# Column sums of two adaLN groups on TensorE, later system scaling, paired norms, later table loads, three banks for the last own blocks

## The diff under test

Five things. (1) scale1 and shift1 are summed on TensorE: `c_k`, broadcast to 32 columns, is the stationary operand, a quarter of the w_ada rows (256 columns) the moving one, and the four quarters go to four groups of 32 partitions; VectorE copies the result and two transposes turn each row into columns. Of the first two products the second runs two steps behind the first and waits for its own weights alone. On GpSimd the taps are copied ahead of the low part. (2) Two dense eighths are put behind the query norms and `SOLVE_WAIT` goes from 14 to 18, so that six more stand ahead of the scaling of the systems. (3) The query norms take two columns per matmul, and they and the first query step wait for three keys in place of four. (4) The tables are loaded when both corners are done, and `recur` loads own weights 8 blocks ahead, not 14. (5) From the last chunk's read on, own blocks rotate over three banks, two of them `ps_kv`.

```diff
@@ project_a @@
+    EARLY_N, FIRST_LAG = 3, 2
+    ROWS, QUARTER = 2, D // 4
+    row_sb = acc[:, 0, 0:ROWS * QUARTER].rearrange("p (j n) -> p j n", j=ROWS)
+    ps_row = ph.ps("row", [P, ROWS, QUARTER])
+    ps_turn = ps[0][:, 0:ROWS * QUARTER].rearrange("p (j n) -> p j n", j=ROWS)
...
@@ load_a @@
-            if no >= A_SLOTS:
-                sp.wait_ge(acc_done, no - A_SLOTS + 1)
+            if ROWS * KD > no - A_SLOTS >= 0:
+                sp.wait_ge(row_done, no - A_SLOTS + 1)
+            elif no >= A_SLOTS:
+                sp.wait_ge(acc_done, no - A_SLOTS - ROWS * KD + 1)
@@ ScalarE @@
-            if k == KD - 3:
-                split(0)
-            if k == KD - 2:
+        split(0)
+        for k in range(KD):
+            if k == 1:
                 split(1)
-        for k in range(KD):
@@ GpSimd, low(n) @@
-            ins = pool.tensor_tensor(w_lo[:, s], raw[:, s, 0:KD * P].rearrange("p (k m) -> p k m", k=KD),
-                                     as_f32(w_hi[:, s]), ALU.subtract)
             if n < N:
-                ins = pool.tensor_copy(taps[:, n], raw[:, s, KD * P:BLK])
-            ins.then_inc(lo_done, 1)
+                pool.tensor_copy(taps[:, n], raw[:, s, KD * P:BLK])
+            pool.tensor_tensor(w_lo[:, s], raw[:, s, 0:KD * P].rearrange("p (k m) -> p k m", k=KD),
+                               as_f32(w_hi[:, s]), ALU.subtract).then_inc(lo_done, 1)
@@ VectorE @@
-        for k in range(KD):
-            if k == 4:
-                ...
-            condition(0, k)
-        normalise(0)
-        normalise(1)
+        dve.wait_ge(std_done, 1)
+        ...
+        def row(j):
+            dve.wait_ge(row_done, KD * (j + 1))
+            dve.tensor_copy(row_sb[:, j], ps_row[:, j]).then_inc(row_copied, 1)
+        def add_bias(j):
+            dve.wait_ge(turned, j + 1)
+            at = slice(GROUPS[j] * KD, (GROUPS[j] + 1) * KD)
+            by_block = "p (q h) -> p q h"
+            cols = ps_turn[:, j].rearrange("p (h q x) -> p q h x", h=2, q=4)[:, :, :, 0]
+            dve.tensor_tensor(g.mod[:, at].rearrange(by_block, h=2), cols,
+                              g.small["b_ada"][:, at].rearrange(by_block, h=2), ALU.add).then_inc(step, 1)
+        for k in range(EARLY_N):
+            normalise(k)
+        row(0)
         dve.wait_ge(ld_small, 16 * 4)
+        add_bias(0)
...
-        for k in range(KD):
-            condition(1, k)
-            if k < 4:
-                normalise(k + 2)
-        normalise(KD - 2)
-        normalise(KD - 1)
-        dve.wait_ge(mod_done, 2)
+        for k in range(EARLY_N, KD):
+            normalise(k)
+        row(1)
+        add_bias(1)
@@ TensorE, product(*blocks) @@
+            for step_k in range(KD + FIRST_LAG * (len(blocks) - 1)):
                 for n in blocks:
+                    k = step_k - FIRST_LAG * (n - blocks[0])
+                    if not 0 <= k < KD:
+                        continue
+                    if n < 2 and k == 0:
+                        pe.wait_ge(lo_done, n + 1)
+                    if n == 0:
+                        pe.wait_ge(hl_done, k + 1)
...
+        def rows(j, ks):
+            for k in ks:
+                no = j * KD + k
+                pe.wait_ge(ld_a[no % A_SLOTS], 16 * (no // A_SLOTS + 1))
+                c_k = g.c_act[:, k:k + 1].to_broadcast([P, P // 4])
+                for q in range(4):
+                    mm = pe.matmul(ps_row[q * 32:(q + 1) * 32, j], c_k, wa[:, no % A_SLOTS, q * QUARTER:(q + 1) * QUARTER],
+                                   start=k == 0, stop=k == KD - 1, skip_group_check=True)
+                mm.then_inc(row_done, 1)
+        def turn(j):
+            pe.wait_ge(row_copied, j + 1)
+            for h in range(2):
+                cols = slice(h * P, (h + 1) * P)
+                mm = pe.transpose(ps_turn[:, j, cols], row_sb[:, j, cols], g.const[:, C_IDENT:C_IDENT + P])
+            mm.then_inc(turned, 1)
...
+        pe.wait_ge(c_done, 1)
+        rows(0, range(4))
         pe.wait_ge(diag_done, 1)
...
-        columns(0)
+        rows(0, range(4, KD))
+        turn(0)
...
-        columns(1)
+        rows(1, range(KD))
+        turn(1)
         product(0, 1)
@@ prepare_order, prepare @@
-SOLVE_WAIT = 14
+SOLVE_WAIT = 18
     side("query_norms")
+    dense(2)
                     sp.wait_ge(solve_step, SOLVED)
+                    sp.wait_ge(corner_done, 2)
...
-                pe.wait_ge(keys_done, PAIRS)
+                pe.wait_ge(keys_done, PAIRS - 1)
...
-                        for par in range(2):
-                            r, col = divmod(2 * b + par, PAIRS)
-                            one, to = C_ONES64 + par * CHUNK, i * PAIRS + col
-                            mm = pe.matmul(ps_c[r * DK:(r + 1) * DK, to:to + 1], q_sq[:, b, place:place + CHUNK],
-                                           g.const[:, one:one + 1], start=True, stop=True)
+                        r, col = divmod(2 * b, PAIRS)
+                        one, to = C_ONES64 + CHUNK - 1, i * PAIRS + col
+                        mm = pe.matmul(ps_c[r * DK:(r + 1) * DK, to:to + 2], q_sq[:, b, place:place + CHUNK],
+                                       g.const[:, one:one + 2], start=True, stop=True)
...
-                pe.wait_ge(*((q_step, b) if b else (keys_done, PAIRS)))
+                pe.wait_ge(*((q_step, b) if b else (keys_done, PAIRS - 1)))
@@ recur @@
-AHEAD_W = 14
+AHEAD_W = 8
...
+    FIRST_SINGLE = sum(s[0] == "own" and s[2] == 1 for s in ORDER[:ORDER.index(("query", WANTED))])
+    FIRST_TRIPLE = sum(s[0] == "own" and s[2] == 0 for s in ORDER[:ORDER.index(("read", CHUNKS - 1))])
+    def own_bank_no(i):
+        if i < FIRST_SINGLE:
+            return i % 2
+        return (0, 2, 3)[(i - FIRST_TRIPLE + 1) % 3] if i >= FIRST_TRIPLE else 0
     def own_bank(i):
-        return ps_own[i % 2 if i < FIRST_SINGLE else 0]
+        return (ps_own + ps_kv)[own_bank_no(i)]
     def own_bank_free(i):
-        return i - 1 if i < FIRST_SINGLE else i
+        return max([0] + [j + 1 for j in range(i) if own_bank_no(j) == own_bank_no(i)])
```

More of the change, by code:

```diff
@@ L117, in project_a @@
     st = ph.sems("st", 2)
+    row_done, row_copied, turned = (ph.sem(n) for n in ("row_done", "row_copied", "turned"))
     c_done, acc_done, eps_set = (ph.sem(n) for n in ("c_done", "acc_done", "eps_set"))
@@ L268, in condition @@
             if k == 0:
-                if j >= 2:
-                    dve.wait_ge(mod_done, j - 1)
+                if j >= ROWS + 2:
+                    dve.wait_ge(mod_done, j - ROWS - 1)
                 ins = dve.tensor_scalar(dst, piece, c_k, None, ALU.mult)
             else:
-                dve.wait_ge(acc_done, no)
+                dve.wait_ge(acc_done, no - ROWS * KD)
                 ins = dve.scalar_tensor_tensor(dst, piece, c_k, dst, ALU.mult, ALU.add)
@@ L306, in _ @@
             dve.tensor_tensor(rstd[:], rstd[:] if k >= 2 else sq[:, 0], sq[:, k % 2], ALU.add).then_inc(sum_done, 1)
-        dve.wait_ge(c_done, 1)
-        for k in range(KD):
-            if k == 4:
[L310 to L315, removed]
-            condition(0, k)
-        normalise(0)
-        normalise(1)
+        dve.wait_ge(std_done, 1)
+        dve.reciprocal(rstd_tok[:], std_tok[:]).then_inc(rtok_done, 1)
+        dve.wait_ge(rtok_done, 1)
+        dve.tensor_tensor(hf[:, 0].rearrange("p (t n) -> p t n", t=TILES),
+                          g.const[:, C_IDENT:C_IDENT + P].unsqueeze(1).to_broadcast([P, TILES, P]),
+                          rstd_tok[:].unsqueeze(2).to_broadcast([P, TILES, P]), ALU.mult).then_inc(diag_done, 1)
+        def row(j):
[11 more added lines that the diff above has]
+        row(0)
         dve.wait_ge(ld_small, 16 * 4)
-        dve.wait_ge(mod_done, 1)
-        dve.tensor_tensor(g.mod[:, KD:2 * KD], ps_mod[:, KD:2 * KD], g.small["b_ada"][:, KD:2 * KD], ALU.add).then_inc(step, 1)
+        add_bias(0)
         dve.wait_ge(step, 1)
@@ L324, in _ @@
                                  ALU.add, ALU.mult).then_inc(step, 1)
-        for k in range(KD):
-            condition(1, k)
-            if k < 4:
-                normalise(k + 2)
-        normalise(KD - 2)
-        normalise(KD - 1)
-        dve.wait_ge(mod_done, 2)
-        dve.tensor_tensor(g.mod[:, 0:KD], ps_mod[:, 0:KD], g.small["b_ada"][:, 0:KD], ALU.add).then_inc(step, 1)
+        for k in range(EARLY_N, KD):
+            normalise(k)
+        row(1)
+        add_bias(1)
         dve.wait_ge(step, 3)
@@ L346, in _ @@
                 condition(*next(later))
-        dve.wait_ge(mod_done, 5)
+        dve.wait_ge(mod_done, len(GROUPS) - ROWS)
         dve.tensor_tensor(g.mod[:, 2 * KD:5 * KD], ps_mod[:, 2 * KD:5 * KD], g.small["b_ada"][:, 2 * KD:5 * KD], ALU.add)\
@@ L358, in product @@
         def product(*blocks):
[L360 to L366, removed]
-                for n in blocks:
+            if blocks[0] >= 2:
+                pe.wait_ge(lo_done, blocks[0] + 1)
+                pe.wait_ge(out_done, blocks[0] - 1)
```

(10 more changed lines are left out.)

## The computation

```python
mod = (silu(c) @ w_ada + b_ada)            # 6 groups of 1024: shift1, scale1, gate1, shift2, scale2, gate2
h = rmsnorm(x, norm1_w) * (1 + scale1) + shift1
proj = h @ w_in                            # attention q/k/v, DeltaNet q/k/v, z, decay, beta, gates
o_a = stick_breaking_attention(sb_q, sb_k, sb_v)
# gated DeltaNet: conv + silu, L2 norms, per chunk T = inv(eye + L), then the recurrence over 16 chunks
o_b = rmsnorm(gated_delta_rule(dq, dk, dv, g, beta), dn_norm_w) * silu(z)
x = x + gate1 * ((gate_a * (o_a @ w_proj_sb) + gate_b * (o_b @ w_proj_dn)) @ w_out)
x = x + gate2 * conv_swiglu(rmsnorm(x, norm2_w) * (1 + scale2) + shift2)
return rmsnorm(x, final_norm_w)
```

## Where the time went without the edit

| what | value |
|---|---|
| time, median of 3 runs | 783.4 us (782.41 to 784.47) |
| profiled execution, its own time | 783.92 us |
| its span on core 2, the slowest | 782.6 us |
| spans of all cores | 767.0 to 782.6 us |
| mean granted clock, core 2 and core 3 (767.0 us) | 0.908 and 0.947 |
| PE, DVE, ACT, POOL busy | 85%, 49%, 32%, 14% |

### Its profile

The page is one execution under the profiler, slowest core; times in us unless marked ns, Lnnn a source line. Parts: engine busy times, 40 slices in busy tenths (PEclk is TensorE's granted clock), DMA queues, the critical chain, the costliest instruction groups (busy, mean ns, idle before and its releaser), DMA issues. The chain is left out here.

```text
span 782.6 us, 13514 instructions; the slowest of 8 cores (767.0 to 782.6 us)
## 1 busy us (share of the span) xinstructions
PE 667.7 (85%) x5570; PEld 560.0 (72%) x5575; DVE 382.8 (49%) x627; ACT 254.0 (32%) x462; POOL 108.1 (14%) x81
## 2 busy tenths in 40 slices
PE   0627898988899679898998999888999969999994
PEld 0416687967667567776887888773468969999994
DVE  3799757537635799950000334324554465444201
ACT  5235323355453244433211122543342012333101
POOL 0021212443121412111211000002331000000000
PEclk9857999889899979999999999996599998999998
DMA  8993576112848736665612988826202699888400
GB/s 262 287 333 133 160 223 209 55 45 84 227 103 226 243 108 198 178 178 188 269 41 97 321 284 264 317 108 238 84 1 62 232 326 346 298 279 273 159 2 27
DMA packets 74783, 146.19 MB, mean 187 GB/s; under 512 B 20897, under 2 KB 40545, under 8 KB 74594
## 3 DMA queue, kind: packets, MB, share of 16 engines
q1 hardware_dynamic: 74722, 145.33, 57.3%
HBM read 123.74 MB, written 21.04 MB: 185 GB/s over the span
## 5 line engine op out<-in xcount | busy, mean ns | idle before, releaser
L1074 PE MATMUL prep_ps_s<-h_hi,h_w_hi 128*128 128x512 f32 x256 | 109.3, 427 | 19.8 <-ACT prep_stage L764 16.7
L1074 PE MATMUL prep_ps_s<-h_lo,h_w_hi 128*128 128x512 f32 x256 | 104.0, 406 | 0.0
L1074 PE MATMUL prep_ps_s<-h_hi,h_w_lo 128*128 128x512 f32 x256 | 103.9, 406 | 0.0
L1074 PEld LDWEIGHTS prep_ps_s<-h_hi,h_w_hi 128*128 128x128 f32 x256 | 50.1, 196 | 36.8 <-issue 15.9
L1939 PE MATMUL tail_ps_b<-tail_h,weights_ring 128*128 128x130 f32 x544 | 62.5, 278 | 0.0
L1939 PEld LDWEIGHTS tail_ps_b<-tail_h,weights_ring 128*128 128x128 f32 x544 | 62.5, 194 | 0.0
L1074 PEld LDWEIGHTS prep_ps_s<-h_hi,h_w_lo 128*128 128x128 f32 x256 | 49.8, 195 | 12.2
L1074 PEld LDWEIGHTS prep_ps_s<-h_lo,h_w_hi 128*128 128x128 f32 x256 | 50.0, 195 | 10.6
L865 POOL TENSOR_TENSOR h_w_lo<-h_raw,h_w_hi 128x1024 fp32r<-128x1024 f32 x15 | 35.7, 2383 | 154.1 <-ACT h_w_hi L745 154.1
L1902 DVE SCALAR_TENSOR_TENSOR tail_u<-tail_ps_b,tail_taps,tail_u 128x128 f32<-128x128 f32 x88 | 30.9, 351 | 41.8 <-ACT tail_u L1846 40.2
L274 DVE SCALAR_TENSOR_TENSOR pa_acc<-table,c_act,pa_acc 128x1024 f32<-128x1024 f32 x35 | 46.8, 1337 | 3.9 <-DMA table<-w_ada_dram 1.6
(11 more groups left out here) (265 smaller groups left out, 1154.3 us busy)
## 6 DMA issues: line engine op xcount, KB each, us to landing
weights_ring<-w_tail_dram SPq DMA_DIRECT2D x79, 512.0 KB, 9.5
table<-w_ada_dram SPq DMA_DIRECT2D x48, 512.0 KB, 13.1
early<-w_tail_dram SPq DMA_DIRECT2D x29, 512.0 KB, 9.2
h_raw<-w_in_dram SPq DMA_DIRECT2D x25, 514.0 KB, 6.2
proj_dram<-prep_stage SPq DMA_DIRECT2D x32, 256.0 KB, 3.7
tables_dram<-table SPq DMA_DIRECT2D x32, 256.0 KB, 4.5
table<-tables_dram SPq DMA_DIRECT2D x16, 512.0 KB, 8.3
table<-proj_dram SPq DMA_DIRECT2D x12, 512.0 KB, 5.7
```

Of the source, the lines that this page charges most:

```text
L1074: mm = pe.matmul(ps[half][:], w, h, start=q == 0 and i == 0, stop=q == KD - 1 and i == 2)
```

## A guess before measuring

TensorE, busy 85% of the span, was taken to set the end almost everywhere, so closing its idle gaps counts. Gains of 5, 2.5, 4.2 and 3 us sum to 14.7; less 1.7 given back: 770.4 us, range 763 to 778.

## Timing with the edit

The kernel now needs 1.5% less time.

| what | before | after |
|---|---|---|
| median of the runs | 783.4 us | 778.87 us (766.12 to 786.59, 4 runs) |
| ratio after / before | | 0.9853, 95% interval 0.9823 to 0.9883 |
| profiled execution, its own time | 783.92 us | 766.12 us |
| its span on the slowest core | 782.6 us, core 2 | 764.8 us, core 1 |
| spans of all cores | 767.0 to 782.6 us | 749.5 to 764.8 us |

The ratio leaves out executions in which one die ran at a lower clock, three of the six on record, the profiled one among them, and the median does not, which is why they disagree. The ratio times 783.4 us is 771.9 us, 11.5 us less than before. The forecast was 770.4 us, with a range of 763 to 778: by the ratio the result is inside, while the plain median lies 0.9 us above it. The profiled execution is the shortest of the six; the three that the ratio counts took 770.7 to 773.72 us.

What follows compares the result with a forecast made beforehand.

Steps and rivals of the forecast that it cites:

- The opening: Start of the kernel: with sums on TensorE, shift1 waits only for loads, products start about 58 us; 5 us gained.
- The four quarter matmuls overlap: Opening's sums on TensorE: the four quarter matmuls of a w_ada tile run at once, as column halves do in a query step.
- the rival: Opening: quarters run one after another, four times 0.94 us a step, ending near 788 us; chance of slower 0.04.
- Query norms: Query norms: half of 3.25 us of matmuls goes, and some of the 2.63 us before them; 2.5 us gained.
- System scaling: TensorE's 11.02 us wait at the system scaling: six more eighths of about 0.7 us run there; at most 4.2 us gained.
- Later table loads: Table loads started later: they hide in slack, 0 us.
- The shorter lead of the weight loads: Own weights loaded fewer blocks ahead in the recurrence: this hides in slack, 0 us.
- The last own blocks: Last own blocks of the recurrence: of 5.1 us of TensorE's waits for ScalarE, about 3 us go.
- 1.7 us given back: Whole kernel: 1.7 us deducted from the gain for a lower clock on the slowest core or gaps reopening on VectorE.

## Review

### Why the prediction was right, and where two of its steps missed

The main cause of the gain is the opening. The kernel before with the new opening alone took 0.9908 of its time (0.9871 to 0.9945), 7.4 us less of 799.66 on that chip; the whole change took 0.9853, 11.5 us less of 783.4, on another. The second is the three banks of the last own blocks, 4.3 to 4.6 us on the mean of the eight cores; the third the query norms, 2.8 us. Against that, moved eighths and gated table loads gave nothing together: with both undone, the last product of phase 2 (`prepare`) came 7.8 us earlier than before, and 7.5 us with both in place.

- **The opening, forecast 5 us: right in mechanism, a little short.** The forecast said that shift1 would hang on the last w_ada tile and be ready at 53.5 us. It hung on that tile and was ready at 51.08 us on the slowest core; the products start at 54.8 us on the mean core, 62.0 before. The tile landed before the first w_in block, whose split began at 50.67, and the forecast had taken that block as the bound. From phase to phase the lead is less exact than this: the same opening reached phase 2 with 7.1 to 9.4 us in seven profiled executions.
- **The four quarter matmuls overlap, assumed from halves that do: right.** A tile's four quarters took 0.91 us at the lower clock; one after another was the rival, priced at four times 0.94 us. The forecast's evidence was thinner than it looked, since it set 1.09 us at the higher clock against 3.76 us at the lower one: at one clock that is 1.09 against about 1.9 us (an estimate, half of 3.76). The Trainium skill, TensorE: Matmul & The Clock Gate, section Why this matters for your kernels, says that outputs of small matmuls at different groups of 32 partitions run at once, and gives 2.38 times for three. By that rule four run at once too; the trace agrees, with 0.91 us for four.
- **Query norms, forecast 2.5 us: right.** 3.25 us of matmuls became 0.89, the wait ahead went from 2.63 to 1.97 us, and the lead of the mean core grows from 7.7 us at the start of phase 2 to 10.5 us at the norms' end. With the new opening alone, and the norms as before, it grows over the same stretch by 0.3 us.
- **System scaling, forecast 4.2 us: the step that failed.** It said that six more eighths of weight blocks, put ahead of the scaling, would run in TensorE's wait while VectorE, nearly full, kept its schedule. VectorE did not: both engines walk one order list, so its next half block moved ahead of the solve as well. The solve started 9.4 us and ended 4.2 us later than with the eighths put back, as much as six eighths last, and TensorE's waits from the norms up to the cross products came to 11.3 us, against 12.0 with the eighths put back and 12.3 before. Besides, the 11.02 us read for the wait was that of one core, whose VectorE waited 4.5 us for the systems by DMA. On four of the eight cores VectorE waited 0.1 to 0.3 us there, and TensorE 6.6 to 6.8 us.
- **Later table loads, forecast 0 because they hide in slack: the second miss.** With the wait of the table loads for the second corner (the gate) taken out alone, the last product of phase 2 went from 7.5 to 11.2 us ahead of before. But with the eighths alone put back it went to 12.5, and with both undone to 7.8. So the gate costs 3.7 us with the eighths moved and saves 4.7 us without. With them, tables, weights and the stage tile's stores are bunched, ScalarE waits 12.55 us for a store (core 6), and TensorE 3.7 us on the mean core. Ungated, without them, four table loads fall on the corner products, and TensorE stops up to 4.55 us in the middle of a block, until 1.46 us after a 16 KB packet of its code has landed. The sum of terms could not have this, since the two parts do not add. The shorter lead of the weight loads was put at 0 as well: the stretch from the last product of phase 2 to the first query step took 73.7 to 74.7 us with it and 75.4 to 76.0 without, so it may have gained 1 to 2 us.
- **The last own blocks, forecast 3 us: right, under-sized.** Six waits of 5.1 us became one of 2.1 us, which saves 3.0 us of waits. The stretch, from first query step to last own block, shrank from 36.3 to 31.8 us, and with one bank put back it took 36.4 us again. The difference is no clock: at a granted clock of 1.00 in both it took 35.4 us with one bank and 30.9 us with three, and TensorE was idle 3.3 us less and busy 1.2 us less.
- **1.7 us given back, for a lower clock or gaps on VectorE.** The total came out at 11.5 us instead of 13.0. That it fits is in part luck: opening, norms and own blocks gained 7.2, 2.8 and 4.5 us where 5, 2.5 and 3 were forecast, 4.0 us more, and this covered the failed term of 4.2 us. No run shows the give-back for what it was named.

The profiled execution shows more gain than the ratio does. It is 17.8 us shorter than the profiled one of before, 766.12 against 783.92 us, and its mean core ends attention 17.8 us earlier, the last core 17.0 us. The other execution of the changed kernel that was profiled, on another chip, has 15.5 us on the mean core. Part of this comes from attention itself, which took 56 us on four cores and 64 us on the others. Two cores of the changed kernel, attention alone:

```profile
512.10:568.30 56.20, 50.08 (x288) 32.77 (x288) 38.34 (x30) 25.22 (x34) 22.55 (x9) 0.94 0.48 168
```

```profile
518.70:582.70 64.00, 58.71 (x287) 36.91 (x288) 35.23 (x30) 25.22 (x34) 22.78 (x9) 0.79 0.43 148
```

The same matmuls, at a granted clock of 0.94 and 0.79. The slowest core sets the time, and in no profiled execution was it one of those at 56 us, so this part helps the mean core more than the metric.

What stays open: why the same kernel is 0.9853 of the kernel before on one chip and 0.9795 on another; why attention's granted clock differs from core to core; whether it is the table loads that hold back TensorE's code; and what the lead of 8 instead of 14 own blocks does by itself, which no run isolated. The lowest ratios measured had one of the two undone, 0.9757 and 0.976, on a chip where the changed kernel itself was not run; they and its 0.9795 elsewhere have intervals that overlap.

### What to carry to other kernels

An engine that idles because another one is late is not a slot to be filled, when both follow one order: work put ahead of the late step brings its share of the other engine's work with it. So look first for what the late engine does in between; moving its late step itself was not tried here. Two edits that change when large transfers start should be tried in all four combinations; here, at the end of the phase, each alone was 3.4 to 4.7 us ahead of neither, and both together were not ahead at all (7.5 us against 7.8). And a gap that waits for no semaphore can be a wait for code: compare its end with the packets of the instruction queue.

### What the runs showed of the hardware

- Four fp32 matmuls of 256 columns with 32-column stationary operands, into four groups of 32 partitions, took 0.91 us at the lower clock (32 records in 3.64 us at a granted clock of 0.50) and 0.48 us at the higher one (32 records in 1.93 us at 1.00). A tile that came alone took 1.08 and 0.64 us.
- At the same matmul TensorE stopped 1.53 us in one kernel and 4.55 us in another, in a run of dense matmuls with no semaphore to wait for, longer with the DMA engines at 96% than at 15%. All 90 stops of over 0.8 us without a semaphore around the cross and corner products, in eight profiled executions, ended 1.23 to 1.61 us after a 16 KB packet of the instruction queue had landed.
- In the three profiled executions with one bank in the last own blocks, no core of 24 did attention in under 62.3 us. In the five with three banks, 14 cores of 40 did it in 56.1 or 56.2 us and five more in 60.4 to 61.0, at clocks of 0.94 and 0.82 to 0.83. The code of attention is the same. Ahead of it TensorE was idle 2.0 to 2.9 us from the first query step to the last own block with three banks, and 5.1 to 6.9 us with one; that this is the reason is not shown.
- The tail, the same in all kernels, took 167 to 169 us at a clock of 0.97 on one chip and 175 to 190 us at 0.83 to 0.92 on two others.
